# Conditioning panels in four column strips of TensorE

### What does this kernel compute?

```python
def ada_mod(cond, w, b, n):
    m = jax.nn.silu(cond) @ w[:, :n * D_MODEL] + b[:n * D_MODEL]
    return m.reshape(m.shape[:-1] + (n, D_MODEL))
```

```python
    lower = jnp.where(strict, jnp.einsum('bhncd,bhnmd->bhncm', k_beta, k) * decay, 0.0)
    a_mat = lower + jnp.eye(C, dtype=jnp.float32)
    rhs = jnp.concatenate([v_beta, k_beta * jnp.exp(g)[..., None]], axis=-1)
    sol = lax.linalg.triangular_solve(a_mat, rhs, left_side=True, lower=True, unit_diagonal=True)
```

### What does the change do?

The 8 matmuls of a conditioning panel go to four strips of 32 columns of TensorE in turn: tile `k` to strip `k % 4`, which writes partitions 32a to 32a + 31 of the bank. The two vectors are padded with zeros to 32 columns (`cwide`), so that a strip writes all its partitions. Each strip adds up two tiles. ScalarE copies all 128 partitions, and the turning matmul has the 128 partitions as its contraction and a 128x2 table `pick`, which is one where the partition modulo 32 is the column; so it adds the four partial sums. VectorE clears `cwide` at the start, and ScalarE writes the Silu into its first two columns after that.

```diff
+STRIP = 32
...
+    out["pick"] = (m % STRIP == c)[:, 0:2]
...
+        cwide = sb("cwide", KD * STRIP)[:, :].rearrange("p (k c) -> p k c", c=STRIP)
...
-            return xpad[0:2, jj % 12, CONV - 1:]
+            return xpad[:, jj % 12, CONV - 1:]
...
-                act.activation(ada_rows(jj), ps[0:2, jj % ADA_BANKS, 0:PC], ACT.Copy).then_inc(ada_out, 1)
+                act.activation(ada_rows(jj), ps[:, jj % ADA_BANKS, 0:PC], ACT.Copy).then_inc(ada_out, 1)
...
             act.wait_ge(cond_loaded, 16)
-            act.activation(cnd, cnd, ACT.Silu).then_inc(cond_ready, 1)
+            act.wait_ge(cwide_clear, 1)
+            act.activation(cwide[:, :, 0:2], cnd, ACT.Silu).then_inc(cond_ready, 1)
...
+            dve.memset(cwide, 0.0).then_inc(cwide_clear, 1)
             dve.memset(xpad[:, :, 0:CONV - 1], 0.0)
...
-                    last = pe.matmul(ps[:, 3, c:c + 2], ada_rows(jj)[:, n * P:(n + 1) * P], ident[0:2, 0:2], start=True, stop=True)
+                    last = pe.matmul(ps[:, 3, c:c + 2], ada_rows(jj)[:, n * P:(n + 1) * P], T("pick"), start=True, stop=True)
...
+                strips = P // STRIP
                 for k in range(KD):
-                    last = pe.matmul(ps[0:2, jj % ADA_BANKS, 0:PC], cnd[:, k, :], W[:, s, k, :], start=(k == 0), stop=(k == KD - 1))
+                    a = k % strips * STRIP
+                    last = pe.matmul(ps[a:a + STRIP, jj % ADA_BANKS, 0:PC], cwide[:, k, :], W[:, s, k, :], start=(k < strips), stop=(k >= KD - strips))
                 last.then_inc(panels_done, 1)
```

More of the change, by code:

```diff
@@ L96 @@
 for _name, _n in (("ident", P), ("upper", P), ("cap", P), ("level", LEVELS * P), ("perm", P), ("cos", SEQ),
-                  ("sin", SEQ), ("one", 1), ("inv_d", 1), ("inv_p", 1), ("eps", 1),
+                  ("sin", SEQ), ("pick", 2), ("one", 1), ("inv_d", 1), ("inv_p", 1), ("eps", 1),
                   ("ln_eps", 1)):
@@ L297, in build @@
         ba_out, ba_turned = sem("ba_out"), sem("ba_turned")
-        ada_out, ada_turned = sem("ada_out"), sem("ada_turned")
+        ada_out, ada_turned, cwide_clear = sem("ada_out"), sem("ada_turned"), sem("cwide_clear")
         beta_ready, gin_ready, log_ready, g_ready = sem("beta_ready"), sem("gin_ready"), sem("log_ready"), sem("g_ready")
```

### What does the profiler show before the change?

The page is one execution under the profiler, slowest core; times in us unless marked ns, Lnnn a source line. Parts: engine busy times, 40 slices in busy tenths (PEclk is TensorE's granted clock), DMA queues, the critical chain, the costliest instruction groups (busy, mean ns, idle before and its releaser), DMA issues.

```text
span 3008.5 us, 31024 instructions
## 1 busy us (share of the span) xinstructions
PE 2670.0 (89%) x12056; PEld 2090.6 (69%) x12056; DVE 894.2 (30%) x1814; ACT 552.9 (18%) x943; POOL 478.9 (16%) x217
## 2 busy tenths in 40 slices
PE   6999899899999997726868898799999897898997
PEld 5866788677678886625746657688744675787886
DVE  2120100122110002394246714532201294623211
ACT  2111010021111102202243322333200012321100
POOL 0010000000100003486522213244200003000000
PEclk9999999999999998958889899799999897998998
DMA  4455344345444443201100222122222330243442
GB/s 147 126 171 165 109 151 145 115 126 167 152 130 139 152 142 119 70 26 57 58 1 15 98 80 77 54 98 98 79 75 70 98 126 28 73 152 112 152 148 91
DMA packets 310993, 315.23 MB, mean 105 GB/s; under 512 B 7153, under 2 KB 310273, under 8 KB 310881
## 3 DMA queue, kind: packets, MB, share of 16 engines
q1 hardware_dynamic: 310256, 311.45, 32.1%
q0 software_dynamic: 624, 2.22, 0.2%
HBM read 312.60 MB, written 1.05 MB: 104 GB/s over the span
## 4 chain that ended last, share of the span: by engine, by line
PE 84%; DVE 9%; POOL 3%; issue 1%; ACT 1%; DMA 1%; DVEq 0%; SPq 0%; ACTq 0%
PE ps L1511 48%; PE ps L938 19%; PE ps L1553 5%; POOL Wlo L433 3%; PE ps L1527 3%; PE ps L1487 2%; DVE Hn L718 2%; PE ps L1481 2%; PE ps L1023 1%; PE ps L1044 1%; DVE small L749 1%; PE ps L972 1%; PE ps L1541 1%; DVE arena L761 1%; PE ps L1534 1%
## 5 line engine op out<-in xcount | busy, mean ns | idle before, releaser
L1511 PE MATMUL ps<-Hn,W 128*128 128x256 f32 (+1 forms) x4352 | 1002.6, 393 | 43.6 <-DVE Hn L686 15.2
L1511 PEld LDWEIGHTS ps<-Hn,W 128*128 128x128 f32 x4352 | 836.5, 193 | 204.3 <-issue 75.5
L938 PE MATMUL ps<-Hhi,Whi 128*128 128x512 f32 x896 | 359.4, 401 | 131.6 <-POOL Wlo L433 90.9
L1511 PE MATMUL ps<-arena,W 128*128 128x256 f32 (+1 forms) x1728 | 460.1, 429 | 9.2 <-ACT arena L579 4.0
L433 POOL TENSOR_TENSOR Wlo<-W,Whi 128x1024 fp32r<-128x1024 f32 x112 | 370.3, 3309 | 580.8 <-ACT Whi L491 580.8
L1511 PEld LDWEIGHTS ps<-arena,W 128*128 128x128 f32 x1728 | 328.9, 191 | 139.0 <-issue 99.6
L938 PE MATMUL ps<-Hlo,Whi 128*128 128x512 f32 x896 | 356.2, 398 | 0.0
L938 PE MATMUL ps<-Hhi,Wlo 128*128 128x512 f32 x896 | 355.8, 397 | 0.0
L938 PEld LDWEIGHTS ps<-Hhi,Whi 128*128 128x128 f32 x896 | 173.0, 193 | 174.8 <-POOL Wlo L433 106.5
L491 ACT ACTIVATE Whi<-W 128x1024 fp32r<-128x1024 f32 x112 | 118.3, 1060 | 514.1 <-PE ps L938 514.1
L938 PEld LDWEIGHTS ps<-Hhi,Wlo 128*128 128x128 f32 x896 | 172.7, 193 | 37.3
(11 more groups left out here) (182 smaller groups left out, 1768.2 us busy)
## 6 DMA issues: line engine op xcount, KB each, us to landing
W<-w_in SPq DMA_DIRECT2D x88, 1024.0 KB, 5.2
W<-w_up SPq DMA_DIRECT2D x66, 1024.0 KB, 5.1
W<-w_ada SPq DMA_DIRECT2D x48, 1024.0 KB, 5.2
W<-w_down SPq DMA_DIRECT2D x32, 1024.0 KB, 5.0
W<-w_gate SPq DMA_DIRECT2D x22, 1024.0 KB, 5.2
W<-w_out SPq DMA_DIRECT2D x16, 1024.0 KB, 5.1
W<-w_down SPq DMA_DIRECT2D x16, 768.0 KB, 4.3
W<-w_pw SPq DMA_DIRECT2D x8, 1024.0 KB, 5.0
```

The costliest lines, as they stand in the source:

```text
L938: last = pe.matmul(ps[:, b, 0:TOK], w[:, n, k, :], h[:, k, :], start=(k == 0 and m == 0), stop=(k == KD - 1 and m == len(passes) - 1))
L1511: last = pe.matmul(ps[:, b, 0:n_tok], W[:, s, k, n * P:(n + 1) * P], rhs(k0 + k), start=(k0 + k == 0), stop=(k0 + k == k_all - 1))
```

### How long did it take before?

| | |
|---|---|
| time of three runs, median | 3014.04 us |
| lowest and highest | 3010.05 and 3014.99 us |
| profiled execution, first to last instruction (span) | 3008.5 us |
| TensorE matmuls busy | 2670.0 us, 89% |
| VectorE, ScalarE, GpSimd busy | 894.2, 552.9, 478.9 us |
| HBM read | 312.60 MB, 104 GB/s over the span |

### Faster or slower?

The kernel now needs 3.4% less time.

The changed kernel takes 2910.81 us (median of 4 runs, 2909.01 to 2917.25) against 3013.6 us before; the ratio is 0.9664, with a 95% interval from 0.965 to 0.9678. That is about 103 us faster, where I had forecast 63: the direction was right, the size belongs to rival A (2915). The median lies 1.2 us under the low end of the range that I gave, 2912 to 3020, and that end was set by A alone; the runs themselves go from 2909.01 to 2917.25. The profiled execution took 2909.01 us with a span of 2907.3, so only 1.7 us lie around a span, not the 5.5 that I took: A with 1.7 would be 2911. Against 3008.5 the span is 101.2 us shorter.

What follows compares the result with a forecast made beforehand. TensorE was taken to bound the kernel; 33.8 us saved a layer less 2.1 for the clock, twice, gave 63.4 us off the 3008.5 span, 2945.1, plus 5.5 around it: 2951 us, range 2912 to 3020.

Steps and rivals of the forecast that it cites:

- rival A: Conditioning panels: four strips run at once, panel 0.89 us, 99 us saved, time 2915; chance 0.13.
- The bound: Whole kernel: TensorE is the path for 84% of the span, almost without a break in both 144.15 us stretches.
- The panel: Conditioning matmuls: a panel falls from 3.54 to 1.99 us, saving 1.55 us each.
- 9 slots: Panel's matmuls: halves of one follow each other, the next's first half overlaps; 1.99 us, time 2951, chance 0.40.
- The walk: One layer's stretch with panels of 2.0 us: 33.8 us saved before the clock's loss, levels 10.86 instead of 13.90 us.
- The subtractions: Inversion levels: VectorE's last subtraction ends a level, at 10.86 us, or 9.8 us under rival A.
- The clock: After the new 3.4 us idle before the transposes: a lower granted clock costs 2.1 us a layer, bounds 0 and 4.
- The loads: Panels' loads by DMA: latency and bandwidth covered, 193 GB/s needed of some 325; cost 0.
- The turn: Turning matmul with 128 weight rows instead of 2: cost 0, bounds 1.3 us to either side.
- Copy, padding, start: ScalarE's copy of 128 partitions: 0; VectorE's clear at the start, hidden, and the wider table: 0, bounds 0 to 0.1 us.

Runs made afterwards that it cites:

- neighbours: The changed kernel with successive pairs of a panel's matmuls sharing a strip (0, 0, 1, 1, 2, 2, 3, 3): 2916.49 us, one run.
- two_strips: The changed kernel with two strips instead of four, and 64 partitions in the copy and the turn: 2960.25 us, one run.
- moved: The changed kernel with VectorE's subtraction from M done first and signalled by itself, and two panels a layer moved into the idle before the transposes: 2903.28 us.
- one_strip: The changed kernel with all eight matmuls of a panel in strip 0, vectors still padded, 32 partitions in copy and turn: 3011.38 us, one run.
- warm: The changed kernel with ten more matmuls in each layer, results unused, in the idle before the transposes: 2913.94 us.

### Why was the prediction right in sign and short in size?

**The bound** was read rightly: TensorE was last through both stretches, and 98 of the 101 us came from them.

**The panel** is the step that failed. I wrote that the two halves of one matmul follow each other and only the next one's first half can run beside the second, 9 slots or 1.99 us. Measured are 4 slots and 1.00 us on the chain. The assumption behind it, matmuls that start in the order of the program, came from a chain in which no two matmuls used different strips, so the rows could not speak for it; neighbours shows that it is false between strips. I had given the right case a chance of 0.13. That the kernel came out faster does not speak for the 9 slots: any overlap of strips gives that sign. The rule of the Trainium skill ("TensorE: Matmul & The Clock Gate", Part 3: Packing small matmuls) on concurrent column tiles agrees with the trace, with 7 ns from one tile's start to the next here where the page states some 4; its sentence that matmuls keep strict order does not agree with neighbours. Its sentence that weight loads overlap only when the row group differs doesn't either: the loads of four strips in the same rows, 110 ns each, all lie inside a slot of 216 ns in which the matmuls before them still run.

**The walk** was right once it has the right panel. For a panel of 2.0 us it gave 112.5 us with the clock's loss, and two_strips with 1.85 us took 111.2. For 0.89 us (rival A) it gave a level of 9.8 us and a layer 49.5 us shorter; measured are 9.76 and 49.0. That it fits so closely is in part luck: A's 1.42 us for a panel with its turn measured 1.34, and the part up to the first level was 1.2 us longer than walked, by the loads and by VectorE. VectorE decided the transposes' start, as said, but with 9.15 us, not 8.45. The 0.7 us are in its four TENSOR_SCALAR instructions, which by the traces wait for GpSimd: in every trace in which they begin before GpSimd's two instructions are over (two_strips and all those with four strips, in both layers) they end 0.93 to 0.95 us after GpSimd's end, whether they take 1.42 us (two_strips) or 2.18 (moved); where GpSimd is done first (before, one_strip) they take 1.13. No experiment moved GpSimd's work by itself. The subtractions decided the level, as said.

**The clock** after the new idle: charged 2.1 us a layer; warm shows 2.0 us, behind an idle of 4.7 us where I had 3.4.

**The loads** were charged nothing. For the 9 slots that may be right; for the real panel they are used in full before the inversion and end two waits of 0.38 and 0.99 us (the list of waits above has 1.4). The third product ends 11.35 us into the stretch, where A's walk has 10.73: about 0.6 us a layer. In the levels 0.74 of the DMA engines was enough.

**The turn** was forecast at 0 with bounds of 1.3 us in all, and that is a second, smaller miss, to the good: at full clock a turn between a product and a panel takes 0.34 us on the chain (at 185.08 above), where it took 0.53. one_strip and two_strips, which contract 32 and 64 partitions, have 0.53 as before; so it is the full 128 rows that make it cheaper, by 0.19 us. The records show where: with 128 rows the turn's first matmul starts 111 ns after the product's last and its second 31 ns later; with 2 or 64 rows these are 205 and 133 ns. The rate of line 1481, 125 ns an instruction, by which I priced it, doesn't show this step from one row count to another. Eleven turns of the first stretch's chain have it, some 2 us a layer; against A's walk, panels of 1.00 instead of 0.89 us take 1.2 of them back.

**Copy, padding, start**: nothing, as forecast. ScalarE's copy of 128 partitions takes 0.38 us, the clear 0.27 us at the very start. The first panel comes 1.1 us later than before. 0.8 us of it are the 16 matmuls of eight columns at 21 us, which took 6.19 us after and 5.39 before: their starts are 427 ns apart eleven times after and seven times before, and then 216 ns. The clock column reads 1.00 there in both, so why the slow starts last longer stays open; no row ties it to the change.

The 3.3 us less outside the stretches are within what executions of one code scatter there (2716.9 and 2720.7 for the changed kernel in two profiles).

### What carries over to other kernels?

Where few stationary columns meet a long moving operand, strips are worth their full factor as long as TensorE is last; work out what becomes last then, here VectorE's subtractions and the loads. Ordering rules read from a trace hold only for the resource that the trace uses: give the case that no row can exclude a chance as large as the case that an inference favours. An idle time of TensorE that the change opens can lower its clock: the one of 4.7 us did, the ones of 1.3 us in the levels did not (granted clock 1.00). And shortened stretches may not appear in full in the total. Where engines other than the bottleneck move closer together in time, look for work that now overlaps, as VectorE's and GpSimd's do here.

### What did the runs show of the hardware?

Two matmuls of different column strips start 7 ns apart, four run side by side at 216 ns a slot, and a strip's queue is not held up by an earlier matmul that waits for another strip. The moving operand of four strips is four different tiles, in float32, and cost nothing extra. At full clock a turn with 2, 32 or 64 rows behind a product with 128 costs 0.19 us more than a turn with 128. VectorE's TENSOR_SCALAR on SBUF tiles ended 0.93 to 0.95 us after GpSimd's TENSOR_TENSOR in every trace in which they overlapped, while the TENSOR_TENSOR of line 1404, which reads PSUM, took its usual 1.23 us beside it. The DMA engines gave 338 to 346 GB/s at a recorded share of 1.02 to 1.08 over the 21 us from 148. The code outside the stretches took 2717 to 2736 us in ten profiled executions, though it is all but the same in all; the stretch 255 to 313 us above shows that the granted clock is a part of it. The four kernels whose stretches are shorter than the changed kernel's all have more of it than both profiles of the changed kernel (2723.6 to 2731.7); but so has two_strips, whose stretches are longer (2736.1). Whether there is a rule stays open.
